# Routing before the root: the second norm's factor applied behind the router, and three reorderings beside it

### What is the reference?

```python
x = x + gate1[:, None] * (merged @ p['w_out'])
h2 = rms_norm(x, p['norm2_g']) * (1.0 + scale2[:, None]) + shift2[:, None]
x = x + gate2[:, None] * expert_choice_moe(h2, p['w_router'], p['w_exp_gate'], p['w_exp_up'], p['w_exp_down'])
...
def expert_choice_moe(h, w_router, w_gate, w_up, w_down):
    aff = jax.nn.softmax(jnp.einsum('bld,de->ble', h, w_router).astype(jnp.float32), axis=-1)
    gate, idx = lax.top_k(jnp.swapaxes(aff, 1, 2), cap)      # 16 experts; 64 sample and 16 prompt tokens each
    xs = jax.vmap(lambda hb, ib: hb[ib])(h, idx)
    hid = jax.nn.silu(jnp.einsum('becd,edf->becf', xs, w_gate)) * jnp.einsum('becd,edf->becf', xs, w_up)
    out = jnp.einsum('becf,efd->becd', hid, w_down) * gate[..., None].astype(h.dtype)
    ...                                                       # added back to the tokens' rows
y = rms_norm(x, final_norm_g)
```

### Which lines change?

The product of the residual and the norm's gain (`scaled`) is transposed and routed without the root; the root's inverse multiplies the logits afterwards (`logits`) and is applied to the stored tile together with the shift (`shifted`). The shift's part of the logits is computed once: its row times the router's weights (`shift_rows`), spread to all partitions (`shift_spread`). The second piece of the output weights is split ahead of the last channel's copies on ScalarE. TensorE's order changes around the last tile, and two groups of products that kept it busy there (`keep_warm`) leave. The fetch of the result tiles waits for the first of the last four weight pieces, not the second. The last three row sums come ahead of the three scalings.

```diff
@@ tr_units
+    out += [(("sw", 0, 0), "act"), (("sw", 1, 0), "dve")]
     for lt in ORDER:
+        if lt == ORDER[4]:
+            out += [(("ix", 1, 0), "dve")]
         out += [(("h2", lt, 0), "act"), (("h2", lt, 1), "act")]
         if lt == ORDER[2]:
             out += [(("af", 1, 0), "act")]
-        if lt == ORDER[3]:
-            out += [(("ix", 1, 0), "dve"), (("ga", 1, 0), "dve")]
+    out += [(("ga", 1, 0), "dve")]
...
-LG_BANK = {lt: OLDEST[4] if lt == NS else OLDEST[3] for lt in range(NT)}
+LG_BANK = {lt: OLDEST[4] if lt == NS else OLDEST[1] if lt == ORDER[-1] else OLDEST[3] for lt in range(NT)}
@@ GpSimd, the end
-            pool.wait_ge(e_landed[LEAD + 1], 16 * STEPS)
+            pool.wait_ge(e_landed[LEAD], 16 * STEPS)
             for lt in Y_ORDER:
                 pool.dma_start(y_tile[:, lt, :], acc_dram[scratch_rows(lt), :]).then_inc(s_fin[lt], 16)
@@ ScalarE
                             z = 2 * ct + f
+                            if z == 14:
+                                split(NTH["wo", 1])
                             act.wait_ge(s_gmul, 24 + z + 1)
...
-            for i in range(1, 4):
-                split(NTH["wo", i])
+            row = tr(("sw", 0, 0))[0:2, 0:NE]
+            nc.scalar.activation(shw[:, 0, :], row, ACT.Copy, scale=ident[0:2, 0:1])
+            nc.scalar.activation(shw[:, 1, :], row, ACT.Copy, scale=ident[0:2, 1:2]).then_inc(tr_read["act"], 1)
+            split(NTH["wo", 2])
+            split(NTH["wo", 3])
...
             h2_to_t(3)
+            h2_to_t(4, (0,))
             norm_root(4)
-            h2_to_t(4)
+            h2_to_t(4, (1,))
@@ VectorE
+            split(NTH["wo", 1])
             dve.wait_ge(s_glo, z)
             nc.vector.tensor_copy(small[:, 61:62], kpow[:, 0:1]).then_inc(s_mixfree, 1)
-            for i in range(1, 4):
-                split(NTH["wo", i])
+            nc.vector.memset(ones[:], 1.0).then_inc(s_mixfree, 1)
+            split(NTH["wo", 2])
+            split(NTH["wo", 3])
...
                     nc.vector.tensor_tensor(x2[:, X2_POS[lt], cs], x2[:, X2_POS[lt], cs], r_tmp[c][:], ALU.add).then_inc(s_x2, 1)
+                    if i == NT - 1:
+                        scaled(i, c)
+            def scaled(i, c):
+                lt = ORDER[i]
+                cs = slice(c * 512, (c + 1) * 512)
+                if i >= 2 and c == 0:
+                    dve.wait_ge(s_h2w[ORDER[i - 2]], 16)
+                    dve.wait_ge(tr_full, TR.full(("h2", ORDER[i - 2], 1)))
+                dve.wait_ge(s_x2, 2 * i + c + 1)
+                nc.vector.tensor_tensor(h2[:, i % 2, cs], x2[:, X2_POS[lt], cs], gs2_b[int(lt == NS)][:, cs], ALU.mult)\
+                  .then_inc(s_u, 1)
+            def inverse_root(i):
+                lt = ORDER[i]
+                dve.wait_ge(s_sqrt, NT + i + 1)
+                tick(nc.vector.reciprocal(small[:, 24 + lt:25 + lt], small[:, 16 + lt:17 + lt]))
-            def second_norm(i):
+            def shifted(i):
...
                 for c in range(2):
                     cs = slice(c * 512, (c + 1) * 512)
-                    tick(nc.vector.scalar_tensor_tensor(out=h2[:, i % 2, cs], in0=x2[:, X2_POS[lt], cs],
-                                                        scalar=small[:, 24 + lt:25 + lt], in1=gs2_b[cnd][:, cs],
-                                                        op0=ALU.mult, op1=ALU.mult))
-                    nc.vector.tensor_tensor(h2[:, i % 2, cs], h2[:, i % 2, cs], sh2_b[cnd][:, cs], ALU.add).then_inc(s_h2, 1)
+                    dve.wait_ge(tr_full, TR.full(("h2", lt, c)))
+                    nc.vector.scalar_tensor_tensor(out=h2[:, i % 2, cs], in0=h2[:, i % 2, cs],
+                                                   scalar=small[:, 24 + lt:25 + lt], in1=sh2_b[cnd][:, cs],
+                                                   op0=ALU.mult, op1=ALU.add).then_inc(s_h2, 1)
+            def second_norm(i):
+                for c in range(2):
+                    scaled(i, c)
+                inverse_root(i)
+                shifted(i)
+            def logits(i):
+                lt = ORDER[i]
+                dve.wait_ge(s_lg, i + 1)
+                tick(nc.vector.scalar_tensor_tensor(out=aff[:, lt, :], in0=bank[LG_BANK[lt]][:, lt * NE:(lt + 1) * NE],
+                                                    scalar=small[:, 24 + lt:25 + lt], in1=sw[:, int(lt == NS), :],
+                                                    op0=ALU.mult, op1=ALU.add))
...
             residual(4)
             prompt_lists()
-            second_norm(4)
+            inverse_root(4)
+            dve.wait_ge(s_lg, 4)
+            for i in range(1, 4):
+                logits(i)
+            shifted(4)
+            logits(4)
             softmax(1, 0, NS)
+            prompt_gates()
...
-            row_sum(0)
-            for j in range(1, NX):
+            for j in range(NX):
                 row_sum(j)
-                row_scale(j - 1)
-            row_scale(NX - 1)
+            for j in range(NX):
+                row_scale(j)
@@ TensorE
-                    pe.wait_ge(s_h2, 2 * i + j + 1)
+                    pe.wait_ge(s_u, 2 * i + j + 1)
...
             def router(i):
-                pe.wait_ge(tr_read["act"], TR_READ_H2[lt])
                 for k in range(KT):
+                    if k % 4 == 0:
+                        pe.wait_ge(tr_read["act"], TR_ACT["h2", lt, k // 4])
...
-                    if i == 3 and k == 0:
-                        ins.then_inc(e_used, 1)
...
             def prompt_spread(unit, top):
...
+                    if unit == ("ix", 1, 0) and c == 0:
+                        ins.then_inc(e_used, 1)
...
             for j in range(4):
+                if j == 1:
+                    shift_rows()
+                if j == 3:
+                    shift_spread()
                 pe.wait_ge(w_lo_done, NTH["wo", j])
...
             h2_transpose(0)
             wo_banks(3)
             wo_chunk(3, 0)
+            h2_transpose(1)
             pe.wait_ge(wo_read, 6)
             router(0)
-            h2_transpose(1)
             wo_chunk(3, 1)
...
             h2_transpose(3)
             last_chunk(1, 0)
             last_chunk(1, 1)
-            router(3)
             pe.wait_ge(s_topp, 1)
             prompt_spread(("ix", 1, 0), top_f)
+            h2_transpose(4, (0,))
+            router(3)
+            h2_transpose(4, (1,))
+            pe.wait_ge(wo_read, 2 * NT)
+            router(4)
             prompt_spread(("ga", 1, 0), top_v)
-            keep_warm(11, 7)
-            h2_transpose(4)
-            keep_warm(4, 7)
-            router(4)
             aff_transpose(0, range(NS))
```

More of the change, by code:

```diff
@@ L365, in build @@
         r_tmp = [at("r_tmp0", 121856, [P, 512]), at("r_tmp1", dead, [P, 512])]
+        sw, shw, ones = at("sw", 109888, [P, 2, NE]), at("shw", 110016, [2, 2, NE]), at("ones", dead + 9472, [2, P])
         x2_sq = at("x2_sq", dead + 7168, [P, D])
@@ L465, in build @@
         dve_step, act_step = sem("dve_step"), sem("act_step")
-        s_sh2, s_lg = [sem(f"s_sh2{i}") for i in range(2)], sem("s_lg")
+        s_sh2, s_lg, s_u = [sem(f"s_sh2{i}") for i in range(2)], sem("s_lg"), sem("s_u")
         wo_full, wo_read = sem("wo_full"), sem("wo_read")
@@ L1167, in norm_root, with h2_to_t @@
                                      scale=1.0 / D).then_inc(s_sqrt, 1)
-            def h2_to_t(i):
+            def h2_to_t(i, js=(0, 1)):
                 if i >= 2:
                     act.wait_ge(s_lg, i - 1)
-                for j in range(2):
+                for j in js:
                     src = tr(("h2", ORDER[i], j))
@@ L1663, in second_norm @@
                     cs = slice(c * 512, (c + 1) * 512)
-                    tick(nc.vector.scalar_tensor_tensor(out=h2[:, i % 2, cs], in0=x2[:, X2_POS[lt], cs],
-                                                        scalar=small[:, 24 + lt:25 + lt], in1=gs2_b[cnd][:, cs],
-                                                        op0=ALU.mult, op1=ALU.mult))
-                    nc.vector.tensor_tensor(h2[:, i % 2, cs], h2[:, i % 2, cs], sh2_b[cnd][:, cs], ALU.add).then_inc(s_h2, 1)
+                    dve.wait_ge(tr_full, TR.full(("h2", lt, c)))
[13 more added lines that the diff above has]
+                                                    op0=ALU.mult, op1=ALU.add))
             def softmax(group, lo, n):
-                dve.wait_ge(s_lg, 1 if group == 0 else NT)
-                lg = bank[LG_BANK[lo]][:, lo * NE:(lo + n) * NE].rearrange("p (a b) -> p a b", a=n)
                 rows = aff[:, lo:lo + n, :]
                 a, b = small[:, 48 + lo:48 + lo + n], small[:, 40 + lo:40 + lo + n]
-                tick(nc.vector.reduce_max(a, lg, AX.X))
-                nc.vector.tensor_tensor(rows, lg, a.unsqueeze(2).to_broadcast([P, n, NE]), ALU.subtract).then_inc(s_rmax, 1)
+                tick(nc.vector.reduce_max(a, rows, AX.X))
+                nc.vector.tensor_tensor(rows, rows, a.unsqueeze(2).to_broadcast([P, n, NE]), ALU.subtract).then_inc(s_rmax, 1)
```

(27 more changed lines are left out.)

### Where does the old version spend its time?

The page is one execution under the profiler, slowest core; times in us unless marked ns, Lnnn a source line. Parts: engine busy times, 40 slices in busy tenths (PEclk is TensorE's granted clock), DMA queues, the critical chain, the costliest instruction groups (busy, mean ns, idle before and its releaser), DMA issues.

```text
span 1966.8 us, 64418 instructions
## 1 busy us (share of the span) xinstructions
PE 1896.0 (96%) x28661; PEld 1423.3 (72%) x28661; DVE 1199.5 (61%) x1976; ACT 394.4 (20%) x909; POOL 407.8 (21%) x406
## 2 busy tenths in 40 slices
PE   8999999999998999999999999999999999999996
PEld 5888899999884788788878566655556565556663
DVE  3532441231556767777677776767777676777674
ACT  4332332222331112111121111111111121111113
POOL 3032009100412130220311213031120302113021
PEclk8999999999999999999999999999999999999998
DMA  8244532212389999999999999999999999999997
GB/s 338 85 158 159 177 114 80 90 50 86 122 346 351 413 406 419 407 411 415 407 417 411 412 414 407 419 407 411 416 412 414 407 419 408 411 415 412 415 410 300
DMA packets 150464, 647.59 MB, mean 329 GB/s; under 512 B 11420, under 2 KB 56344, under 8 KB 134024
## 3 DMA queue, kind: packets, MB, share of 16 engines
q1 hardware_dynamic: 134576, 617.71, 78.3%
q0 software_dynamic: 15648, 29.02, 5.1%
q10 hardware_dynamic: 184, 0.06, 0.0%
HBM read 632.47 MB, written 14.40 MB: 329 GB/s over the span
## 4 chain that ended last, share of the span: by engine, by line
PE 56%; DMA 28%; DVE 9%; issue 3%; SPq 2%; ACT 1%; POOL 1%; POOLq 0%; DVEq 0%; ACTq 0%
DMA ring<-in_w_exp_gate_dram 25%; PE bank L2064 16%; PE bank L2493 12%; PE bank L2521 7%; PE bank L2510 6%; DVE sums L1790 4%; PE bank L2503 4%; PE bank L2185 3%; PE bank L2332 3%; SPq L584 2%; DVE hid_t L1855 2%; DMA ring<-in_w_exp_down_dram 1%; PE bank L2418 1%; PE bank L2035 1%; PE bank L2046 1%
## 5 line engine op out<-in xcount | busy, mean ns | idle before, releaser
L1790 DVE TENSOR_TENSOR sums<-ring 128x704 f32<-128x704 f32 x744 | 609.4, 885 | 249.7 <-DMA ring<-in_w_exp_gate_dram 209.2
L2493 PE MATMUL bank<-ring,hid_t 128*32 128x256 f32 x8184 | 473.5, 384 | 34.1 <-DVE hid_t L1862 33.4
L2521 PE MATMUL bank<-ring,xs_t 128*32 128x352 f32 x5952 | 448.0, 459 | 0.2 <-issue 0.2
L2493 PEld LDWEIGHTS bank<-ring,hid_t 128*32 128x32 f32 x8184 | 282.2, 111 | 198.5 <-DVE hid_t L1862 40.4
L2521 PEld LDWEIGHTS bank<-ring,xs_t 128*32 128x32 f32 x5952 | 248.7, 110 | 184.8 <-issue 123.3
L2510 PE MATMUL bank<-sums,xu_a 128*32 128x176 f32 x5952 | 252.9, 313 | 0.2 <-issue 0.2
L2510 PEld LDWEIGHTS bank<-sums,xu_a 128*32 128x32 f32 x5952 | 208.6, 110 | 18.6 <-issue 0.6
L847 POOL TENSOR_TENSOR small<-kpow 128x2 f32<-128x2 f32 x31 | 13.3, 428 | 968.4 <-DVE out_rows L1923 806.2
L1224 ACT ACTIVATE v_both<-bank 128x176 f32<-128x176 f32 x31 | 9.8, 317 | 843.5 <-PE bank L2510 843.5
L2064 PE MATMUL bank<-act_hi,wt_hi 128*128 128x320 f32 x448 | 138.8, 310 | 0.8 <-DVE rtmp L1582 0.8
L1332 DVE TENSOR_TENSOR wt_lo<-raw_t,wt_hi 128x2048 fp32r<-128x2048 f32 x25 | 57.5, 2301 | 134.4 <-ACT wt_hi L944 134.4
(11 more groups left out here) (389 smaller groups left out, 2351.6 us busy)
## 6 DMA issues: line engine op xcount, KB each, us to landing
ring<-in_w_exp_gate_dram SPq DMA_DIRECT2D x127, 1408.0 KB, 25.2
ring<-in_w_exp_up_dram SPq DMA_DIRECT2D x127, 1408.0 KB, 27.7
ring<-in_w_exp_down_dram SPq DMA_DIRECT2D x96, 1536.0 KB, 25.8
ring<-in_w_exp_down_dram SPq DMA_DIRECT2D x32, 1024.0 KB, 30.1
raw_t<-in_w_ada_dram SPq DMA_DIRECT2D x16, 1024.0 KB, 5.3
raw_t<-in_w_in_dram SPq DMA_DIRECT2D x14, 1024.0 KB, 5.1
a_raw<-in_w_ada_dram SPq DMA_DIRECT2D x8, 1024.0 KB, 16.8
raw_t<-in_w_branch_gate_dram SPq DMA_DIRECT2D x8, 1024.0 KB, 5.4
```

The source lines that it names most:

```text
L1790: nc.vector.tensor_tensor(sums[:, (N_SUM * i + j) % SUM_SLOTS], w[:, k, :, n, :], w[:, kk, :, nn, :], ALU.add if sign > 0 else ALU.subtrac ...
L2493: ins = mm(bank[5 + x // 2][c * Q:(c + 1) * Q, x % 2 * DC:(x % 2 + 1) * DC], hid_t[:, f, x * Q:(x + 1) * Q], w[:, j, c * DC:(c + 1) * DC], ...
L2521: ins = mm(bank[UP_BANK[x]][c * Q:(c + 1) * Q, 0:FC], xs_t[:, x, k * Q:(k + 1) * Q], w[:, kk, c * FC:(c + 1) * FC], start=k == 0, stop=k = ...
```

### How long did it take before?

| what | value |
|---|---|
| median of 3 runs | 1967.24 us |
| profiled execution: its own time, its span | 1968.58 us, 1966.8 us |
| TensorE (PE) busy, share of the span | 1896.0 us, 96% |
| VectorE (DVE) busy | 1199.5 us, 61% |
| bytes moved, mean rate | 647.59 MB, 329 GB/s |
| rate in the expert loop, slices of 49 us | 402 to 420 GB/s, engines 9 tenths or more |
| rate in 560 to 570 us, and in 600 to 620 us | 219 GB/s, and 286 GB/s |
| TensorE busy in 520 to 530 us | 8.51 of 10 us |
| TensorE's granted clock in 590 to 600, 600 to 620, 620 to 640 us | 0.83, 0.91, 1.00 |

### Faster or slower?

About level: a run takes 0.49% more time than it did.

The changed kernel takes 1977.51 us (median of 4 runs, 1974.84 to 1981.16) against 1966.95 us before: ratio 1.0049, interval 1.0037 to 1.0062 (the quotient of the two medians is 1.0054). It is slower, by about 10 us. The profiled execution took 1974.84 us with a span of 1973.0 us, 6.2 us longer than the span before; it was the quickest of the four, so the traces account for 6.2 us, and what made the other three up to 6 us longer was not recorded.

What follows compares the result with a forecast made beforehand. Full transfer engines bound the long expert loop, so gains come from bringing the weight stream forward before it and from the tail: 3.5 + 1.5 + 1.3, about 6.3 us, hence 1961.0 us, between 1957.0 and 1965.5.

Steps and rivals of the forecast that it cites:

- the first of the sum: Before the expert loop: the samples' rows gathered 3 to 4 us sooner than 609.78 us, counted as 3.5 us.
- The softmax sooner: Router's arm before the gather: softmax needs only root and logits, near 588.7 instead of 593.73 us, 5 us sooner.
- The store sooner: Normed tile's store before the gather: one pass and some 0.6 us of waits leave, starting 2 to 2.5 us sooner.
- the later arm: Whichever ends later before the gather: last residual, tile's store and eight small loads, or the router with its softmax.
- The split: TensorE before the loop: earlier split frees 1.5 us, of which the new small products take back most.
- The early fetch: Tail: result tiles' fetch waits for the first last piece, starts some 3.5 us sooner; shared engines, so 1.5 us counted.
- The row sums: Tail: three row sums in a block spare the last one the 1.4 us scaling ahead; counted 1.3 us.
- The rival named for slower: TensorE's clock falls before the first expert without warming products, early fetch delays last weights; 1972 us; slower 0.04.

Runs made afterwards that it cites:

- products in the two gaps: Changed kernel plus 24 and 20 small extra TensorE products in its waits before the first router and the transposed prompt affinities; 1977.20 us, ratio 1.0038.

### Why was the prediction wrong?

The prediction was 1961.0 us, about 6.3 us faster, from a gather of the samples' rows 3 to 4 us sooner, 1.5 us from an earlier fetch of the result tiles and 1.3 us from row sums done together. The measured time is 1977.51 us, about 10 us slower, and the gather starts at 616.65 us in place of 609.78, 6.9 us later.

**The step that failed** is the first of the sum, the gather 3 to 4 us sooner: it took the start of the last residual, 584.07 us, as given and counted only what follows. The change defers the root on all five tiles. On the last it shortens a path on which everything waits; on the four before it TensorE did not wait for the normed tile (its only such waits, 0.28 and 0.73 us, were on the last), and deferring the root makes VectorE wait. The tile is shifted in place, so the shift has to wait until TensorE has transposed the unshifted product: 21.5 us in four waits that VectorE did not have before. Behind them in VectorE's order stand the third residual and the prompt's softmax, for which TensorE then waits 3.09 and 2.55 us and falls to a lower clock after each; and behind them stand the shifted tiles, for whose end and whose store two of the early weight requests wait. The last residual came at 590.70 us, 6.6 us later, before any part of the path that the prediction counted.

**The main cause, shown:** with the first four tiles normed as before the change and every other part of it kept, the kernel took 1966.69 us (ratio to before 0.9986, against 1.0049 for the whole change). The kernel before with the early split, the early fetch and the row sums alone, and no deferred root, took 1965.49 us (0.9982). So on the last tile alone the deferred root does no harm, but no gain from it shows either.

**How it reaches the end, shown:** the expert loop is bound by the transfer of weights, as the prediction said. What counts before it is how many bytes have been requested in time. By 640 us the changed kernel has moved 3.0 MB less than before, 7.3 us at 412 GB/s; the loop's last gate piece lands 7.1 us later. Mending VectorE's order alone, so that the residual and the softmax stand ahead of the shifts, gave TensorE all its time back (last residual at 583.40 us) and still left the kernel at 1972.56 us (1.0020), since two requests behind the shifts came 7 us late. Letting the prompt's tile alone be normed as before freed the first of these requests and left it at 1976.45 us (1.0039), since the next ones hang on TensorE.

**Point by point.**

- The softmax sooner: said 5 us after the same residual; measured 4.1 us in the changed kernel (9.66 to 5.56 us), 3.4 us with the root deferred on the last tile alone (6.26 us). The softmax comes sooner as the prediction argued.
- The store sooner: said 2 to 2.5 us; measured 0.7 us (6.86 to 6.20 us after the residual). The pass over the tile that left saves 1.4 us, but three tiles' logits, 0.8 us, were put ahead of the shift, and the 0.6 us of waits that were to leave did not: the root's inverse starts 2.96 us after the residual in both. In the changed kernel the store then took 13.47 us to land in place of 11.41.
- The gather sooner, after the later arm: said 3 to 4 us. In the changed kernel it comes 25.95 us after the residual, no sooner than the 25.71 us before. In the kernel with the last tile alone deferred it comes after 23.66 us, 2.1 us sooner. But there it isn't turned into time: without its warming products TensorE has a granted clock of 0.52 and 0.50 in 588 to 596 us, and the first sample products take 20.88 us in place of 19.2; putting extra products there cost as much as it gave (1968.23 us, 0.9998).
- The split: said 1.5 us, most of it taken back by the small products; measured 1.8 us without these products and 0.5 us with them, from the first product of the projection to the first transpose. Right.
- The early fetch: said 1.5 us; measured from the last gate piece to the first result tile 56.61 us before and 56.28 us after, 0.3 us. The fetch waits one piece less, starts 5.1 us sooner after that gate piece, and then takes 12.68 us in place of 7.94, since the remaining weights are still being moved. The Trainium skill's page "DMA: Bandwidth & Descriptors", section "Issuing engines are not separate DMA queues", says that transfers started by different engines run on the same 16 transfer engines and interleave; the trace agrees: the fetch is started by GpSimd, the weights by SyncE, and the fetch got 4.7 us longer.
- The row sums: said 1.3 us; measured 0.55 us from the first result tile to the end of the span. The last row sum starts 1.4 us sooner after that tile, as said (11.97 to 10.57 us). But the first row is now scaled only after all three sums, so the three rows' scatters run one right behind the other on GpSimd, some 1.3 us apart, and the last of them, which ends the chain, starts 15.95 us after that tile in place of 16.42.
- The rival named for slower, TensorE's clock without the warming products and an early fetch that delays the last weights, came nearest with its time, 1972 us, by luck: its reasons were others. The clock did fall where the products had been (0.55 and 0.50 in 596 to 604 us), but the first sample products took 19.23 us, as before (19.18). The fall that cost time came at 560 to 580 us, behind VectorE's waits; and with the early fetch kept and no deferred root the kernel is faster than before.

**Open:** why the changed kernel's four executions spread over 6.3 us (1974.84 to 1981.16). The traced one was the quickest, so 6.2 us are traced of about 10. The slowest of the four also has the lowest mean granted clock (0.980, the traced one 0.985), which does not show the cause. Two variants that were traced at 1977.17 us (the prompt's tile normed as before) and 1977.86 us (products in the two gaps) had moved 3.8 and 4.1 MB less than before by 640 us, so the same loss can reach that size, but for the changed kernel this is only argued. No run gave the shift a buffer of its own, so that writing in place is what makes VectorE wait is read from the code and the waits, not from a run without it. The early split, the early fetch and the row sums were not timed one by one; their figures are read from traces.

### What carries over to other kernels?

Applying a factor later shortens a path only for the tile on which somebody waits; for the others it adds a dependency, and when the late step works in place, it makes the writer wait for every reader. Before such a change, list what stands behind the new wait in that engine's order, here the next residual, a softmax and the memory of two transfers, and ask who waits for each. Where a later stage is bound by transfers, count the bytes moved by the time it starts: in five kernels here that number told how much later the last weights landed to within 0.8 us, also where TensorE was in time.

### What was not expected of the hardware?

- A fetch of five tiles of 512 KB that started one weight piece sooner landed its first tile hardly sooner: 12.68 in place of 7.94 us, beside one piece more of weights (1536 KB) still under way.
- TensorE's clock fell after waits of some 3 us in a stretch where it otherwise worked without a pause: 1.00 to 0.83 in 560 to 580 us, and a chunk of 24 products took 7.06 and 7.26 us in place of 5.5.
- Small products that keep the clock up cost their own time when they outlast the wait: 24 of them took 5.36 us in a gap of 3.09 us.
